# Two heads in the two row halves of TensorE: attention and indexer scores of a sparse-attention layer

### What does this kernel compute?

```python
def block(bi):                                   # 128 queries
    sc = relu(einsum('bqhd,bsd->bqhs', qb, k_idx))        # 8 indexer heads of 64
    I = einsum('bqh,bqhs->bqs', wb, sc)
    I = where(pos <= tq, I, -inf)
    _, idx = top_k(I, 128)
    c_sel = c_kv[idx]
    q_abs = einsum('bqhd,chd->bqhc', (cqb @ w_uq), w_uk)  # 16 heads of 64
    logits = einsum('bqhc,bqkc->bqhk', q_abs, c_sel) * 64 ** -0.5
    logits = logits - slopes * (tq - idx)                 # ALiBi
    prob = softmax(where(valid, logits, -inf))
    o = einsum('bqhc,chd->bqhd', einsum('bqhk,bqkc->bqhc', prob, c_sel), w_uv)
```

### What was edited?

The other head's zeros go: scores contract over 64 partitions, and two neighbouring units stand in partitions 0 to 63 and 64 to 127. Indexer units are put in pairs of heads of one tile. Scores take four banks in place of two in both stages; attention's outputs take two in place of four. The slope is moved out of the mask: the queries are scaled by -1 / (8 * slope), and one VectorE instruction adds the distance mask, multiplies by the slope and takes the minimum; the exponential then takes scale -1. GpSimd divides three units of four (before two) and VectorE the fourth; VectorE takes one copy of transposed probabilities of four from ScalarE. The transposes follow the scores by 6 units (before 4), the value matmuls by 8 (before 6).

```diff
-        KI = three(w2[:, 2048:3072], SEQ)
-        QH = wide[1][:, :].rearrange("p (u c s) -> p u c s", u=2, c=8)
+        KI = w2[:, 2048:2560]
+        QH = three(wide[1][:, 0:4096], SEQ)
...
-            units = [(t, h) for h in range(IH) for t in SEL]
+            units = [(t, 2 * c + u) for c in range(IH // 2) for t in SEL for u in range(2)]
...
-                            if i >= 2:
-                                pe.wait_ge(s_relu, i - 1)
-                            pe.matmul(PS[:, 6 + i % 2, 0:width[t]], QI[:, h // 2, t * P:(t + 1) * P],
-                                      KI[:, h % 2, 0:width[t]], start=True, stop=True).then_inc(s_is, 1)
+                            if i >= 4:
+                                pe.wait_ge(s_relu, i - 3)
+                            hd = slice((h % 2) * HD, (h % 2 + 1) * HD)
+                            pe.matmul(PS[:, 4 + i % 4, 0:width[t]], QI[hd, h // 2, t * P:(t + 1) * P],
+                                      KI[hd, 0:width[t]], start=True, stop=True).then_inc(s_is, 1)
...
-                            act.activation(QH[0:HD, 0, j, :], src[0:HD, :], ACT.Copy, scale=HD ** -0.5)
-                            act.activation(QH[HD:P, 1, j, :], src[HD:P, :], ACT.Copy, scale=HD ** -0.5)\
-                               .then_inc(up.sem_of(0), 1)
+                            act.activation(QH[0:HD, j, :], src[0:HD, :], ACT.Copy,
+                                           scale=-HD ** -0.5 / SLOPE[2 * j])
+                            act.activation(QH[HD:P, j, :], src[HD:P, :], ACT.Copy,
+                                           scale=-HD ** -0.5 / SLOPE[2 * j + 1]).then_inc(up.sem_of(0), 1)
...
-                            dve.wait_ge(s_acc, i - len(SEL) + 1)
+                            dve.wait_ge(s_acc, i if h % 2 else i - per_chunk + 2)
...
-            LAG_R, LAG_T, LAG_V = 1, 4, 6
+            LAG_R, LAG_D, LAG_T, LAG_V = 2, 3, 6, 8
+            divider = [1 if j % 4 == 3 else 0 for j in range(N)]
+            copier = [1 if j % 4 == 1 else 0 for j in range(N)]
...
-                                if j >= 2:
-                                    pe.wait_ge(s_l, j - 1)
-                                pe.matmul(PS[:, j % 2, 0:width[t]], QH[:, h % 2, h // 2, t * P:(t + 1) * P],
-                                          KH[:, h // 2, 0:width[t]], start=True, stop=True).then_inc(s_s, 1)
+                                if j >= 4:
+                                    pe.wait_ge(s_l, j - 3)
+                                hd = slice((h % 2) * HD, (h % 2 + 1) * HD)
+                                pe.matmul(PS[:, j % 4, 0:width[t]], QH[hd, h // 2, t * P:(t + 1) * P],
+                                          KH[hd, h // 2, 0:width[t]], start=True, stop=True).then_inc(s_s, 1)
+                        for j in (i - LAG_T, i - LAG_T + 1):
...
-                        dve.scalar_tensor_tensor(g, DMASK[t], -slope[h], PS[:, i % 2, 0:width[t]],
-                                                 ALU.mult, ALU.add).then_inc(s_l, 1)
-                        dve.wait_ge(s_l, i + 1)
-                        dve.tensor_reduce(nmax[:, i:i + 1], g, AX.X, ALU.max, negate=True).then_inc(s_max, 1)
+                            dve.tensor_tensor_reduce(LG[i % LGS][:, 0:width[t]], PS[:, i % 4, 0:width[t]], DMASK[t],
+                                                     SLOPE[h], -LOWEST, ALU.add, ALU.min,
+                                                     nmax[:, i:i + 1]).then_inc(s_l, 1)
...
+                        j = i - LAG_T - 1
+                        if 0 <= j < N and copier[j] == 1:
+                            copy_turned(dve, dve.tensor_copy, j)
...
-                            act.activation(g, g, ACT.Exp, bias=nmax[:, i:i + 1],
+                            act.activation(g, g, ACT.Exp, bias=nmax[:, i:i + 1], scale=-1.0,
...
-                        pool.tensor_scalar(g, g, rden[:, i:i + 1], None, ALU.mult).then_inc(s_n[0], 1)
-                        pool.wait_ge(s_n[0], i // 2 + 1)
+                            pool.tensor_scalar(g, g, rden[:, i:i + 1], 1.0, ALU.mult, ALU.mult).then_inc(s_n[0], 1)
```

More of the change, by code:

```diff
@@ L1419, in build @@
         m8 = {1: w2[:, 3376:3384], 2: w2[:, 3384:3392], 3: w2[:, 3392:3400]}
+        SLOPE = [2.0 ** (-8.0 * (h + 1) / AH) for h in range(AH)]
         SEL = list(range(1, T))
@@ L1451, in latents @@
             s_is, s_relu, s_acc, s_mask = sem(f"{n}_is"), sem(f"{n}_relu"), sem(f"{n}_acc"), sem(f"{n}_mask")
-            s_half, s_inv = sem(f"{n}_half"), sem(f"{n}_inv")
+            s_inv = sem(f"{n}_inv")
             up = Jobs(f"{n}_up", ["act"] * 24)
-            units = [(t, h) for h in range(IH) for t in SEL]
+            units = [(t, 2 * c + u) for c in range(IH // 2) for t in SEL for u in range(2)]
             per_chunk = 2 * len(SEL)
@@ L1495, in _ @@
                     pe.wait_ge(s_keyc, 2)
-                    pe.wait_ge(s_half, 2)
+                    pe.wait_ge(s_wic, 1)
                     scores(0)
@@ L1508, in _ @@
                         m.then_inc(s_full, 1)
-                    pe.wait_ge(s_wic, 1)
                     pe.wait_ge(s_relu, len(units))
@@ L1549, in rectify @@
                                 act.wait_ge(s_acc, i - 1)
-                            act.activation(relu[i % 2][:, 0:width[t]], PS[:, 6 + i % 2, 0:width[t]], ACT.Relu)\
+                            act.activation(relu[i % 2][:, 0:width[t]], PS[:, 4 + i % 4, 0:width[t]], ACT.Relu)\
                                .then_inc(s_relu, 1)
@@ L1554, in _ @@
                     for u in range(2):
-                        act.activation(KI[u * HD:(u + 1) * HD, u, :], PS[0:HD, 4, :], ACT.Copy)\
+                        act.activation(KI[u * HD:(u + 1) * HD, :], PS[0:HD, 4, :], ACT.Copy)\
                            .then_inc(s_keyc, 1)
@@ L1649, in _ @@
                 def _(pool):
[L1650 to L1653, removed]
                     for n_, t in enumerate(SEL):
-                        pool.wait_ge(s_acc, len(units) - len(SEL) + n_ + 1)
+                        pool.wait_ge(s_acc, len(units) - per_chunk + 2 * n_ + 2)
                         d = IS[t][:, t * P:(t + 1) * P]
@@ L1660, in _ @@
                         pool.wait_ge(s_mask, n_ + 1)
[L1661 to L1665, removed]
             Stages.end()
@@ L1682, in attention, with so_far, plain @@
             N = len(units)
-            LAG_R, LAG_T, LAG_V = 1, 4, 6
-            s_s, s_l, s_max, s_p = sem(f"{n}_s"), sem(f"{n}_l"), sem(f"{n}_max"), sem(f"{n}_p")
-            s_r, s_n = sem(f"{n}_r"), [sem(f"{n}_n_{e}") for e in ("pool", "dve")]
-            s_pt, s_ptc, s_pv = sem(f"{n}_pt"), sem(f"{n}_ptc"), sem(f"{n}_pv")
+            LAG_R, LAG_D, LAG_T, LAG_V = 2, 3, 6, 8
+            divider = [1 if j % 4 == 3 else 0 for j in range(N)]
+            copier = [1 if j % 4 == 1 else 0 for j in range(N)]
+            s_s, s_l, s_p, s_r = sem(f"{n}_s"), sem(f"{n}_l"), sem(f"{n}_p"), sem(f"{n}_r")
+            s_n = [sem(f"{n}_n_{e}") for e in ("pool", "dve")]
+            s_pt, s_pv = sem(f"{n}_pt"), sem(f"{n}_pv")
+            s_ptc = [sem(f"{n}_ptc_{e}") for e in ("act", "dve")]
             s_o = [sem(f"{n}_o_{e}") for e in ("act", "dve")]
-            slope = [2.0 ** (-8.0 * (h + 1) / AH) for h in range(AH)]
+            def so_far(owner, j):
+                return owner[:j + 1].count(owner[j])
             def finish(eng, copy, half, t):
-                eng.wait_ge(s_pv, AH // 2 * (t + 1))
-                copy(MC[:, 4 * half:4 * half + 4, t * P:(t + 1) * P], three(PS[:, 4 + 2 * (t % 2) + half, :], P))\
+                eng.wait_ge(s_pv, AH // 2 * t + 4 * half + 4)
+                copy(MC[:, 4 * half:4 * half + 4, t * P:(t + 1) * P], three(PS[:, 6 + half, :], P))\
                     .then_inc(s_o[half], 1)
+            def plain(act):
+                return lambda o, a: act.activation(o, a, ACT.Copy)
             with nc.Block() as block:
@@ L1702, in _ @@
                                 t, h = units[j]
-                                if j >= 2:
-                                    pe.wait_ge(s_l, j - 1)
-                                pe.matmul(PS[:, j % 2, 0:width[t]], QH[:, h % 2, h // 2, t * P:(t + 1) * P],
-                                          KH[:, h // 2, 0:width[t]], start=True, stop=True).then_inc(s_s, 1)
-                            j -= LAG_T
+                                if j >= 4:
[4 more added lines that the diff above has]
+                        for j in (i - LAG_T, i - LAG_T + 1):
                             if 0 <= j < N:
                                 t, h = units[j]
-                                pe.wait_ge(s_n[j % 2], j // 2 + 1)
+                                pe.wait_ge(s_n[divider[j]], so_far(divider, j))
                                 if j >= 2:
-                                    pe.wait_ge(s_ptc, j - 1)
+                                    pe.wait_ge(s_ptc[copier[j - 2]], so_far(copier, j - 2))
                                 for kb in range(t + 1):
```

(63 more changed lines are left out.)

### What does the profiler show before the change?

One profiled execution on the slowest core, in us unless ns is written; L12 is line 12 of the kernel. 1 busy time (PEld: TensorE's weight loads), 2 busy tenths in 40 slices (PEclk: granted clock), 3 DMA queues, 4 the chain that ended last, 5 costly groups with the idle time before them and its releaser, 6 DMA issues. The chain is left out here.

```text
span 1738.4 us, 16759 instructions
## 1 busy us (share of the span) xinstructions
PE 1445.6 (83%) x5992; PEld 651.4 (37%) x5992; DVE 407.6 (23%) x972; ACT 316.3 (18%) x656; POOL 219.6 (13%) x319
## 2 busy tenths in 40 slices
PE   7998968777777778879999999967777787778698
PEld 6885542222222222234444565532222222222243
DVE  3425340000000000043167684330000000000062
ACT  3211011110101000122234672111101010101021
POOL 0000022111111111100001241031111111111000
PEclk8999969999999999989999999969999999999989
DMA  7108169999999999864200005399999999999550
GB/s 270 49 25 327 71 226 316 421 420 420 421 421 421 421 421 420 328 247 152 103 0 1 1 2 207 120 238 402 420 421 421 421 421 420 421 420 410 215 206 37
DMA packets 144344, 482.44 MB, mean 278 GB/s; under 512 B 18912, under 2 KB 20964, under 8 KB 144296
## 3 DMA queue, kind: packets, MB, share of 16 engines
q1 hardware_dynamic: 131336, 463.76, 67.6%
q0 software_dynamic: 10752, 16.85, 2.7%
q10 hardware_dynamic: 2208, 1.20, 0.2%
HBM read 474.91 MB, written 23.63 MB: 287 GB/s over the span
## 5 line engine op out<-in xcount | busy, mean ns | idle before, releaser
L889 PE MATMUL PS<-wide,w 128*64 128x512 f32 x1984 | 453.2, 603 | 96.2 <-ACT w L907 50.2
L902 PE MATMUL PS<-slim,w 128*64 128x512 f32 x992 | 241.6, 631 | 44.5 <-DVE w L917 44.5
L889 PEld LDWEIGHTS PS<-wide,w 128*64 128x64 f32 x1984 | 135.2, 138 | 374.7 <-issue 223.9
L914 DVE TENSOR_TENSOR w<-w,PS 128x256 f32<-128x256 f32 x64 | 27.0, 422 | 885.9 <-ACT w L911 885.9
L902 PEld LDWEIGHTS PS<-slim,w 128*64 128x64 f32 x992 | 79.1, 143 | 167.1 <-issue 109.1
L911 ACT ACTIVATE w<-PS 128x256 f32<-128x256 f32 x64 | 24.5, 383 | 517.2 <-PE PS L889 517.2
L1303 PE MATMUL PS<-wide,XT 128*128 128x512 f32 x256 | 111.5, 593 | 0.0
L1193 ACT ACTIVATE w<-PS,w 128x512 f32<-128x512 f32 x64 | 44.0, 687 | 365.3 <-PE PS L902 365.3
L1110 POOL COPY w<-w 128x1 uint32 (+1 forms) x64 | 11.7, 183 | 711.3 <-ACT w L1193 711.3
L896 PE MATMUL PS<-ident,w 128*128 128x128 f32 x128 | 28.0, 301 | 60.1 <-DVE w L914 47.9
L863 POOL DMA_INDIRECT w<-x_rows,w x64 | 67.6, 1056 | 56.9 <-POOL w L1103 55.6
(11 more groups left out here) (221 smaller groups left out, 1544.8 us busy)
## 6 DMA issues: line engine op xcount, KB each, us to landing
wide<-in_moe_w_gu SPq DMA_DIRECT2D x124, 2048.0 KB, 23.7
slim<-in_moe_w_down SPq DMA_DIRECT2D x62, 2048.0 KB, 24.6
w<-in_moe_w_gu SPq DMA_DIRECT2D x4, 2048.0 KB, 19.4
w<-y_rows SPq DMA_DIRECT2D x16, 512.0 KB, 9.2
wide<-in_ple_w_gate SPq DMA_DIRECT2D x4, 2048.0 KB, 13.8
w<-in_ab_w_in SPq DMA_DIRECT2D x2, 2048.0 KB, 13.9
w_in<-in_ab_w_in SPq DMA_DIRECT2D x2, 2048.0 KB, 7.4
x_rows<-X SPq DMA_DIRECT2D x8, 512.0 KB, 3.0
```

Source lines behind the costliest of these rows:

```text
L889: m = pe.matmul(PS[u * SLOTS:(u + 1) * SLOTS, 2 + q, :], xeT[q][:, k, :], gu[k].rearrange("p (a u c) -> p a u c", a=2, u=2)[:, :, u, :], s ...
L902: m = pe.matmul(PS[u * SLOTS:(u + 1) * SLOTS, 6 + q, :], gT[:, k, :], dn[k][:, u * NB:(u + 1) * NB], start=(k == 0), stop=(k == FF // P - 1))
```

### How long did it take before?

| | |
|---|---|
| time, median of 3 runs (lowest, highest) | 1747.21 us (1746.86, 1748.9) |
| span of the profiled execution | 1738.4 us |
| TensorE busy | 1445.6 us (83%) |
| VectorE busy | 407.6 us (23%) |
| ScalarE busy | 316.3 us (18%) |
| GpSimd busy | 219.6 us (13%) |
| indexer scores on TensorE, first to last start (L1476) | 858.3 to 890.5 us |
| attention scores on TensorE, first to last start (L1705) | 968.1 to 1050.5 us |

### Faster or slower?

Run time stayed within half a per cent, down by 0.28%.

| | before | changed |
|---|---|---|
| median time, 14 runs each | 1747.03 us (1744.28 to 1749.97) | 1742.64 us (1738.39 to 1745.79) |
| ratio to before, 95% interval | | 0.9972 (0.9962 to 0.9981) |
| span of the profiled execution | 1738.4 us | 1736.8 us |
| indexer scores, first start to the latents' start | 858.70 to 890.98: 32.3 us | 864.74 to 890.64: 25.9 us |
| from there to the first attention score | to 968.08: 77.1 us | to 969.73: 79.1 us |

The account below looks back on a forecast made before the run. The prediction took TensorE to bound the kernel where the change acts, through the score matmuls in attention. From 1747.2 us it took 8 for attention and 4 for the indexer: 1735 us, range 1727 to 1742.

Parts of the forecast that it names:

- 4 us from the indexer: Indexer scores: each of four chunks saves 0.97 us; selection and latents follow the scores' end, so 4 us come through.
- 8 from attention: Attention: 8.6 us from overlapping scores and perhaps 2 in narrow tiles, against 3 us of waiting; 8 us less.
- VectorE's sums bound the last two chunks: End of the indexer scores: VectorE's sums of 0.75 us, not TensorE's matmuls, set the pace of the last two chunks.
- The step that all of it comes through: After the indexer scores: top-k selection and latents both follow the scores' end, so 4 us come through.
- three steps in place of four: Attention's score pairs: neighbours overlap, passes of one matmul follow each other; 0.43 us off a 512-column pair, 8.6 us in all.
- the case that the prediction named for full overlap: Score matmuls in row halves: if the halves overlap fully, the kernel ends near 1728 us.
- TensorE's wait for the copies: Attention's wide tiles: VectorE's copy stands behind a later pair's scores; TensorE waits some 0.6 us every second pair, 3 us.
- the way in which the kernel could end slower: Attention: VectorE's copies and GpSimd's divisions stall TensorE 1 us or more every pair beyond savings; about 1752 us, slower 0.05.
- fewer sums and more banks: Attention's narrow tiles: fewer sums on VectorE and four banks give perhaps 2 us.
- VectorE's merged instruction: Attention: merging VectorE's mask and maximum takes 0.69 us off each head, but shortens little by itself.

### Why was the prediction too low?

It forecast 1735 us: 4 us from the indexer and 8 from attention. Measured were 1742.64 us, 4.4 less than before. The direction was right, the size was not, and the time was outside the range of 1727 to 1742.

**The main cause of what was measured.** The gain was small because the time that attention's shorter scores set free came back as a wait of TensorE for one copy, through that copy's place in VectorE's program. With the copy moved ahead of the masked minimum that it stood behind, and nothing else, attention took 82.8 us in place of 88.9 and the kernel 1732.65 us, ratio 0.9911 in place of 0.9972. Without attention's row halves, and with the rest of the change kept, the kernel took 1742.73 us, ratio 0.9971, the same as with them. What gain there was came for the larger part from the indexer: of the 7.2 us of the profiled stages, its scores gave 6.4, 2.0 were lost again on the way to attention, and attention gave 2.8. Without the indexer's row halves alone its scores took 29.2 us in place of 25.9 and the kernel 1745.52 us, ratio 0.9986.

**The indexer: 4 us, under-sized.** Its scores went from 32.3 to 25.9 us. The scores of two heads overlapped more fully than was thought (2.49 us for a chunk of six units, 3.87 with full rows, so 1.4 us saved and not 0.97), and the waits for ScalarE went too. That VectorE's sums bound the last two chunks is borne out: with 7.4 us of sums behind them they took 6.78 us together, 0.96 less than with full rows (7.74). The step that all of it comes through was not so: the stretch from there to attention took 79.1 us against 77.1. TensorE waited 1.86 us in place of 1.16 for the latents that ScalarE scales, and its clock was at 1.2 GHz for 6.8 us of it in place of 3.4. Over all profiled executions the stretch took 77.1 to 77.6 us in the three with 3.4 us at that level and 78.9 to 79.2 in the five with 6.8; one kernel with the long wait is among the three, so the longer time at the lower level did not come every time.

**Attention: how the row halves overlap.** The step was that the two passes of one matmul follow each other while neighbours overlap, three steps in place of four. It was read off the value matmuls in the two column halves, 1.02 us where 1.73 would be needed in a row. In the trace of the kernel before, these records start in twos, 0.007 us apart: eight steps of 0.108 us and 0.16 on top, which is full overlap. The score pairs of the changed kernel do the same, two steps and 0.2 us: 1.06 us for a pair of 512-column scores, not 1.3, and 1.82 with full rows. Over the widths that is an estimated 8 x 2.5 x 0.67 = 13 us and not 8.6. The Trainium skill, "TensorE: Matmul & The Clock Gate", section "Part 3: Packing small matmuls — row/col tiling", says that matmuls in different row groups run concurrently; this trace agrees, with 1.06 us against the 1.73 of four records in a row. So the case that the prediction named for full overlap, a time near 1728 us, had its condition fulfilled, and the kernel took 1742.64 us all the same: what stood against it was larger.

**Attention: the wait for the copies on VectorE.** This is the step that failed. It put TensorE's wait for the copies at 0.6 us in every second pair of the two wide tiles, and counted 3 us; those are eight pairs, so 4.8 us by its own figure. It measured 0.77 to 0.95 us there, 6.9 us, and stood in the narrow tiles too, 9.6 us over 13 waits in all. It was also taken as independent of the overlap, and it is not. In a pair with the wait, VectorE stands idle until the pair's first score is there, takes its minimum and only then copies the older unit, whose PSUM bank TensorE needs for the next transposes. From the start of the first score to those transposes that is 2.67 us in the last tile, with row halves and with full rows alike. The overlap hastens the second score, which is not on that chain, so what it saved there came back as wait: 0.95 us against 0.25 with full rows, and 4.25 us for the pair in both. Only in every other pair did it gain, 3.11 us against 3.81. With the copy moved, every pair of the last tile took 3.11 us in place of 4.25 and 3.11 in turn. The prediction had named this stall as the way in which the kernel could end slower; it came in every second pair, not in every one.

The Trainium skill, "TensorEngine Tiling (Array Packing)", section "PSUM Bottleneck", says that after a fourfold faster TensorE the copy out of PSUM may set the pace, and that both ScalarE and VectorE should be used for it. The change does share it, and here neither engine's capacity was short (6.4 of 10 us each in the last tile). With all copies on ScalarE alone attention took 83.9 us, less than the 88.9 with the copies shared, and with them shared in the better order 82.8. The order within the sharing engine decided.

**The clock, which the prediction left out.** TensorE was at 1.2 GHz for 6.8 us of attention before, and for 13.7 after. The same attention with 20.5 us at that level took 2.2 us longer than with 13.7, so the 6.8 more cost an estimated 2 us, against the gain forecast. The four kernels with row halves in the two narrow tiles (the changed one, the two that freed the copy, and the one with the indexer's halves undone) spent 13.7 to 20.5 us there, the four with full rows 0 to 6.8. With the copy moved, full rows in the narrow tiles alone went with 0 us in place of 20.5, on another chip. The timed runs bear it out. On one chip, ten runs of the kernel with full rows in attention alone had a mean granted clock of 0.956 to 0.960 over the whole execution (middle 0.9585), and ten of the kernel with full rows in the indexer alone 0.952 to 0.956 (middle 0.954). The difference is an estimated 16 us more at the lower level per execution, where the two profiles have 17 in attention. The 14 runs of the changed kernel had 0.950 to 0.958 (middle 0.954), the kernel before 0.956 to 0.963 in 19 (middle 0.959). With the copy moved, TensorE shows busy for 10.00 of 10 us (976 to 986) with row halves, at 0.50, and for 9.64 of 10 with full rows, at 1.00. The Trainium skill, "TensorE: Matmul & The Clock Gate", section "Part 1: The HAM clock gate (the "warmup" mystery)", says that the throttled state is the default and that activity releases it. The trace agrees for full rows, where before the change 2.4 GHz came back after 6.8 us; with row halves, 19.5 us of unbroken work passed at 1.2 GHz. Why the row halves go with the lower level is open.

**The balance.** The two narrow tiles, for which 2 us were expected from fewer sums and more banks, went from 31.8 to 30.6 us with 6.8 us more at the lower clock, the wide ones from 59.9 to 58.3. In attention the overlap gives about 13 us, the wait takes 9.6 and the clock 2; that leaves near 2, and 2.8 were measured. This is an estimate from single traces. With the indexer's 6.4 and the 2 lost on the way, the profiled stages give 7.2 us. The medians give 4.4, with an interval from 3.3 to 6.6. The changed kernel's profiled execution was the second fastest of its 14 runs, at a mean clock of 0.956 where their middle is 0.954. That is an estimated 7 us more at the lower level in a middle run, worth some 2 us by the price above, and so a part of the difference; the rest is open.

**VectorE's merged instruction.** The prediction gave it little by itself. It took 0.69 us at 512 columns and 0.08 for reading out the minimum, for the 0.69 and 0.69 of the two before. No kernel undid it alone, so its own worth stays open.

### What carries over to other kernels?

When work is moved to an engine with time to spare, ask behind what it will stand in that engine's order. A copy of old data behind an instruction that waits for new data makes two engines idle in turn, and 1.05 us of idle VectorE ahead of 0.95 us of idle TensorE is how that looks in a timeline. The two overlapping score matmuls brought the second result sooner and not the first, so where a chain hung on the first, the gain came back as a wait. And look at the granted clock of each stage after such a change: here the narrow tiles took 5.6 us longer with row halves, at 1.2 GHz for most of them, than with full rows, at 2.4. Row halves in the wide tiles and full rows in the narrow ones gave the shortest attention, 77.2 us.

### What did the runs show of the hardware that was not expected?

- Two f32 matmuls of 64 rows each in the two row halves, one behind the other in the program, ran together: their records start 0.007 us apart, and it took 1.06 us for two of 512 columns (1.82 with full rows), 2.49 us for six of 256 to 512 columns (3.87 with full rows).
- With row halves in attention's narrow tiles TensorE was at 1.2 GHz for 13.7 to 20.5 us, in one kernel for 19.5 us of work without a break; with full rows it was back at 2.4 after 3.4 to 6.8 us, or never fell. The mean granted clock of ten timed runs each was 0.954 against 0.9585.
- The 0.2 us beside two steps of a score pair stand half before the second passes start (0.53 us where a step is 0.43) and half between the last pass and the transposes (0.53 again). With full rows only the first half is there: 1.82 us are four steps and 0.1.
- GpSimd's division of 512 columns went from 1.65 us to 0.69 (some of 0.85), when it was written with two operations, times the scalar and times 1.0, in place of one. The mean over all widths goes from 1110 ns before (32 divisions) to 550 after (48, the second number behind the bar in this view of groups). No kernel undid that alone, and the loads of the other engines changed with it, so the cause is not shown.

```profile
L1792 POOL TENSOR_SCALAR w<-w 128x128 f32<-128x128 f32 (+3 forms) x48 | 26.4, 550 | 131.7 <-DVE w L1756 131.2
```
